# Writing the last norm's result to a packed SBUF tile, so that each store is 128 long runs

## The chip, the cores and the metric

The kernel runs on 8 cores of one Trainium2 chip, as one program that every core executes on its own slice of the sequence. No core waits for another. The metric is the device time of the slowest core, in microseconds (us). The time before is a median of 651.31 us over 3 runs (650.35 to 700.5).

## The reference

One inference step of a trunk of two layers. Each layer is a mixer (a state-space scan in the first, a short gated convolution in the second) and a causal convolutional feed-forward part; each half-layer ends in a residual sum and a layer norm over the 1024 features. Cut to the last steps, which are all that the change touches:

```python
def layer_norm(x, g, b):
    xf = x.astype(jnp.float32)
    mu = jnp.mean(xf, axis=-1, keepdims=True)
    var = jnp.mean(jnp.square(xf - mu), axis=-1, keepdims=True)
    return ((xf - mu) * lax.rsqrt(var + LN_EPS) * g.astype(jnp.float32) + b.astype(jnp.float32)).astype(x.dtype)
...
    f, fb = conv_ffn(h, ffn_buf[i], p['ffn_w_up'][i], p['ffn_conv_w'][i], p['ffn_conv_b'][i], p['ffn_w_down'][i])
    x = layer_norm(ALPHA * x + gate[:, None, :] * f, p['ln_g'][i, 1], p['ln_b'][i, 1])
return x, ...
```

Here x is y of the result: 1024 prompt tokens and 8 decode tokens of 1024 features, float32. Each core owns 128 prompt tokens and 1 decode token, so it stores 129 tokens.

## The kernel before

Features lie on partitions: a tile such as `H` is 128 partitions x 8 chunks (`KC`) x 135 columns (`NT`). Chunk k and partition p are feature 128k + p. The 135 columns are 6 halo tokens (`HALO`), 128 own tokens and 1 decode token; only the last 129 belong to the result.

The weights stream through a ring of SBUF slots in transfers that SyncE (SP) issues, and TensorE works through them in the order S5 mixer, first feed-forward, short convolution, second feed-forward. After each half-layer comes `norm(li)`, which is written once for each engine. For the last one, `norm(3)`:

- TensorE sums the residual `XA` over the features (L633), VectorE (DVE) subtracts the mean in two halves (L1241), ScalarE (ACT) squares them (L823), TensorE sums the squares (L641), ACT and DVE form the inverse deviation (L827, L1246 to L1250), and DVE multiplies the two halves by it (L1254).
- Then gain and bias are applied, one chunk to an instruction: ACT takes the even chunks (L833), DVE the odd ones (L1258), both from `XW` into columns 6 to 134 of `H`. Each instruction raises a semaphore (`s_hk` of ACT, `s_yo` of DVE).
- SP waits for two chunks of each engine, issues the store of chunks 0 to 3 (L353), waits for two more of each, issues the store of chunks 4 to 7, and then waits until all seven stores of the program have landed (`s_out`). That wait is the last thing in the program. Where the trace names it, it stands under L102, a line of the library that ends the program.

The DRAM tensor `yT` is 128 x 8 x 129: a partition's four chunks of one half lie there in one piece of 4 x 516 = 2,064 bytes. In `H` the chunks lie 540 bytes apart and only 516 of them are stored, so a store is 128 x 4 runs of 516 bytes, 264,192 bytes in all, and there are two stores.

Shortly before, SP stores four small tensors (L346 to L349), which are contiguous in SBUF and in DRAM: 128 runs each.

`SCR` is a scratch tile of the first mixer: the planes `YP`, the products `EP`, the temporaries `TMP` and others are views of it. Nothing uses it after that mixer.

Of the kernel before, what the change touches and what calls it, by code (L numbers as in the profile page):

```python
# [21 lines left out]
ACT = mybir.ActivationFunctionType  # L22
# [4 lines left out]
KC = D // 128  # L27
SEQ = 1024
OWN = SEQ // CORES
HALO = 6  # L30
WIN = HALO + OWN
NT = WIN + 1
# [66 lines left out]
def trunk_kernel(nc, xw, xp, cT, wada, bada, win, wring, lam, bT, cS, dT, h0T, ident, pmask, hmask, lnp,  # L99
                 wadat, crow, cwf, cwc, stf, stc, yT, sfin, fb, fst, cb, cst):  # L100
    ctx = ExitStack()
    with ctx:  # L102
# [3 lines left out]
        def sb(name, shape, dt=F32):  # L106
# [6 lines left out]
        XW = sb("XW", [128, KC, NT])  # L113
        XA = sb("XA", [128, KC, NT])
        H = sb("H", [128, KC, NT])
# [28 lines left out]
        SCR = sb("SCR", [128, 8 * QP * NT + 4 * QP * NPOW])  # L144
# [8 lines left out]
        YP = SCR[:, 0:8 * QP * NT].rearrange("p (n i a t) -> p n i a t", n=2, i=4, a=QP)  # L153
        EP = [SCR[:, 4 * QP * NT * n:4 * QP * NT * n + 4 * QP * PB * GC].rearrange("p (i a b x c) -> p i a b x c", i=2, a=QP, b=PB, x=2)
              for n in range(2)]
        PT = SCR[:, 4 * QP * NT:4 * QP * NT + 4 * 2 * NPOW].rearrange("p (i x) -> p i x", i=4)
        V = [TMP[:, i * QP * WIN:(i + 1) * QP * WIN].rearrange("p (a t) -> p a t", a=QP) for i in range(4)]
        W4 = [TMP[:, i * QP * NPOW:(i + 1) * QP * NPOW] for i in range(4)]
# [10 lines left out]
        LNP = sb("LNP", [128, 4, 2, KC])  # L169
# [96 lines left out]
        s_yo = sem("output_half_ready")  # L266
        s_out = sem("outputs_stored")
# [29 lines left out]
        @block.sync  # L297
        def _(sp):
            sp.dma_start(CV[:, :, :], cT).then_inc(s_c, 16)
            sp.dma_start(IDN[:, :], ident).then_inc(s_id, 16)  # L300

            def load_slot(i):
                if WHERE[i][2] is not None:
                    sp.wait_ge(*slot_used(WHERE[i][2]))
                elif i >= S_GLU + NSLOT + 2:
                    sp.wait_ge(s_w, KC)
                elif i >= S_GLU + NSLOT:
                    sp.wait_ge(s_pre, 2 * KC)
                src = wada[ADA_AT.index(i)] if i in ADA_AT else wring[W_AT.index(i)]
                n = D * FILL.get(i, 3)  # L310
                sp.dma_start(slot(i)[:, 0:n], src[:, 0:n]).then_inc(s_ring[WHERE[i][0]], 16)

            def load_win(j):
                if j >= WBUF:
                    sp.wait_ge(s_pre, 2 * (j - WBUF + 1))
                sp.dma_start(WIN_W[:, j % WBUF], win[j]).then_inc(s_win[j % WBUF], 16)

            for i in range(ADA_FIRST):
                load_slot(i)
            sp.dma_start(XW[:, :, :], xw).then_inc(s_x, 16)  # L320
            load_win(0)
            sp.dma_start(BR[:, :, :, :], bT).then_inc(s_br, 16)
            for p in range(2):
                sp.dma_start(HP[:, :, 512 * p:min(512 * (p + 1), 128 * PB)], xp[p][:, :, 0:min(512, 128 * PB - 512 * p)])\  # L324
                    .then_inc(s_xp[p], 16)
            sp.dma_start(CR[:, :, :, :], cS).then_inc(s_cr, 16)
            load_win(1)
            i = ADA_FIRST
            for j in range(KC):
                for n in range(ADA_LOOP[j]):  # L330
                    load_slot(i)
                    i += 1
                if j == 0:
                    for dst, src in ((H0[:, :, :], h0T), (DSK[:, :], dT), (LNP[:, :, :, :], lnp),
                                     (CWF[:, 0], cwf[:, 0]), (CWF[:, 1], cwf[:, 1]), (STF[:, 0], stf[:, 0]),
                                     (STF[:, 1], stf[:, 1]), (CWC[:, :, :], cwc), (STC[:, :, :], stc)):
                        sp.dma_start(dst, src).then_inc(s_cst, 16)
                if j + WBUF < KC:
                    load_win(j + WBUF)
            for i in range(S_GLU, NSLOTS):  # L340
                load_slot(i)
            sp.wait_ge(s_st, 1)
            sp.dma_start(sfin, SF[:, :, :, :]).then_inc(s_out, 16)
            sp.wait_ge(s_prod, 2 * FC + KC)
            sp.wait_ge(s_t, 4 * FC)
            sp.dma_start(fb, FB[:, :, :, :]).then_inc(s_out, 16)  # L346
            sp.dma_start(fst, STF[:, :, :, :]).then_inc(s_out, 16)
            sp.dma_start(cb, CB[:, :, :]).then_inc(s_out, 16)
            sp.dma_start(cst, STC[:, :, :]).then_inc(s_out, 16)  # L349
            for h in range(2):  # L350
                sp.wait_ge(s_yo, 2 * h + 2)
                sp.wait_ge(s_hk, 4 * KC + 2 * h + 2)
                sp.dma_start(yT[:, 4 * h:4 * h + 4, :], H[:, 4 * h:4 * h + 4, HALO:NT]).then_inc(s_out, 16)  # L353
            sp.wait_ge(s_out, 16 * 7)


# [2 lines left out]
        def _(pool):  # L359
# [23 lines left out]
            pool.tensor_tensor(SEL[:, :], IDN[:, 0:2], IDN[:, 32:34], ALU.add)  # L383
            pool.tensor_tensor(PT[:, 0, 0:2], IDN[:, 64:66], IDN[:, 96:98], ALU.add)
            pool.drain()
# [333 lines left out]
        def _(act):  # L719
# [98 lines left out]
            def norm(li):  # L818
                cols = slice(C0[li], NT)
                adas = list(norm_adas(li)) if li < 3 else []  # L820
                for h in range(2):
                    act.wait_ge(s_cent, 2 * li + h + 1)
                    act.activation(Y[:, 4 * h:4 * h + 4, cols], XW[:, 4 * h:4 * h + 4, cols], ACT.Square).then_inc(s_sq, 1)  # L823
                for i in adas[:1]:
                    take_ada(i)
                act.wait_ge(s_var, li + 1)
                act.activation(LT[:, cols], BK[7][:, 256 + C0[li]:256 + NT], ACT.Abs_reciprocal_sqrt, bias=EPST[:, :]).then_inc(s_sd, 1)  # L827
                for i in adas[1:2]:
                    take_ada(i)
                for k in range(KC):  # L830
                    act.wait_ge(s_xn, 2 * li + k // 4 + 1)
                    if li == 3 and k % 2 == 0:
                        act.activation(H[:, k, HALO:NT], XW[:, k, HALO:NT], ACT.Identity, bias=LNP[:, 3, 1, k:k + 1],  # L833
                                       scale=LNP[:, 3, 0, k:k + 1]).then_inc(s_hk, 1)
                    elif li < 3:
                        if k == 0 and li:
                            act.wait_ge(s_lc, li + 1)
                        act.activation(H[:, k, own], XW[:, k, own], ACT.Identity, bias=LCB[:, li + 1, k, 0:1],  # L838
                                       scale=LCG[:, li + 1, k, 0:1]).then_inc(s_hk, 1)
                        if k % 2:  # L840
                            for i in adas[2 + k // 2:3 + k // 2]:
                                take_ada(i)
                for i in adas[6:]:
                    take_ada(i)
# [34 lines left out]
        def _(dve):  # L879
            ts, tt, stt = dve.tensor_scalar, dve.tensor_tensor, dve.scalar_tensor_tensor  # L880
            fence = dve.drain
            M, A, S_ = ALU.mult, ALU.add, ALU.subtract
# [351 lines left out]
            def norm(li):  # L1234
                c0 = C0[li]
                cols = slice(c0, NT)
                adas = list(norm_adas(li)) if li < 3 else []
                dve.wait_ge(s_mean, li + 1)
                for h in range(2):
                    ks = slice(4 * h, 4 * h + 4)  # L1240
                    tt(XW[:, ks, cols], XA[:, ks, cols], bc(BK[7][:, cols].unsqueeze(1), [128, 4, NT - c0]), S_).then_inc(s_cent, 1)  # L1241
                if 0 < li < 3:
                    factors(li + 1)

                dve.wait_ge(s_sd, li + 1)
                stt(VT[:, cols], BK[7][:, 256 + c0:256 + NT], EPS, LT[:, cols], A, M)  # L1246
                fence()
                stt(VT[:, cols], VT[:, cols], -0.5, LT[:, cols], M, M)
                fence()
                stt(VT[:, cols], VT[:, cols], 1.5, LT[:, cols], A, M)  # L1250
                fence()
                for h in range(2):
                    ks = slice(4 * h, 4 * h + 4)
                    tt(XW[:, ks, cols], XW[:, ks, cols], bc(VT[:, cols].unsqueeze(1), [128, 4, NT - c0]), M).then_inc(s_xn, 1)  # L1254
                fence()
                if li == 3:
                    for k in range(1, KC, 2):
                        ts(H[:, k, HALO:NT], XW[:, k, HALO:NT], LNP[:, 3, 0, k:k + 1], LNP[:, 3, 1, k:k + 1], M, A).then_inc(s_yo, 1)  # L1258
                    return
                halo_and_decode(li + 1)  # L1260
                for i in adas:
                    take_mod(i)
                for k in range(KC):
                    ts(XA[:, k, cols], XW[:, k, cols], LNA[:, li, 0, k:k + 1], LNA[:, li, 1, k:k + 1], M, A)
                fence()
# [203 lines left out]
```

## Time and profile before

| | |
|---|---|
| median of 3 runs | 651.31 us (650.35 to 700.5) |
| the profiled execution, its own time | 654.71 us |
| its span, first to last instruction of the slowest core (core 3) | 652.9 us |
| spans of the eight cores | 644.8 to 652.9 us |
| TensorE busy on core 3 | 597.0 us, 91% of the span |
| the two stores of y on core 3, issue to landing | 7.7 to 9.2 us |
| SP's last wait on core 3 | 8.7 us |

The profiled execution took 1.8 us more than the span of its slowest core, and 3.4 us more than the median of the runs. A view of the profile shows one core; where nothing else is said it is core 3. "Landing" is the moment when the semaphore of a transfer has reached its count. "SPq" is SP's own instruction queue. GB/s of a window is what the core's 16 DMA engines moved in it.

### The profile page before, as it was taken

How to read it: one execution, taken by the hardware profiler on the slowest of the kernel's cores; microseconds unless marked ns; L12 is line 12 of the kernel's file. 1: busy time of each engine (PE TensorE's matmuls, PEld its weight loads, DVE VectorE, ACT ScalarE, POOL GpSimd, SP SyncE). 2: the span in 40 equal slices, each digit the busy share in tenths (PEclk: the TensorE clock that was granted, in tenths of full speed). 3: DMA queues.
4: the chain of work that ended last, by engine and by line, in shares of the span. 5: the costliest groups of instructions: out<-in, count | busy, mean ns of one | idle time of the engine just before them, and what ended most of it. 6: DMA issues, size and time to landing. Idle time of an engine off the chain costs nothing.

```text
span 652.9 us, 13481 instructions; the slowest of 8 cores (644.8 to 652.9 us)
## 1 busy us (share of the span) xinstructions
PE 597.0 (91%) x5456; PEld 546.4 (84%) x5456; DVE 345.5 (53%) x1075; ACT 167.4 (26%) x511; POOL 47.2 (7%) x99
## 2 busy tenths in 40 slices
PE   2758997999999999899999999999999999999981
PEld 0337887888898898897999999978999799999981
DVE  5878499799878984824322222253332533223242
ACT  1025221431223223105322222232000522222212
POOL 2292920000000000000000000000000000000000
PEclk9678998997999999899999999999999999999996
DMA  8999437156083938899999878889998878888004
GB/s 225 324 313 322 119 120 226 47 182 221 7 227 83 314 122 234 283 285 333 342 342 339 299 285 295 291 275 333 340 348 302 300 246 295 301 298 292 27 16 33
DMA packets 21054, 156.42 MB, mean 240 GB/s; under 512 B 3840, under 2 KB 6656, under 8 KB 9216
## 3 DMA queue, kind: packets, MB, share of 16 engines
q1 hardware_dynamic: 20416, 155.45, 73.3%
q8 instruction: 43, 0.70, 0.5%
q10 hardware_dynamic: 576, 0.11, 0.1%
q14 instruction: 19, 0.16, 0.1%
HBM read 154.71 MB, written 0.84 MB: 238 GB/s over the span
## 4 chain that ended last, share of the span: by engine, by line
PE 84%; DMA 6%; SPq 3%; issue 2%; DVE 1%; ACT 1%; DVEq 0%
PE bank L657 31%; PE bank L666 14%; PE bank L512 14%; DMA RING<-in_wada 6%; PE bank L446 5%; PE bank L613 5%; PE bank L458 3%; PE bank L555 3%; PE bank L490 2%; PE bank L541 2%; PE bank L633 2%; SPq L324 1%; PE bank L567 1%; PE bank L641 1%; PE bank L526 1%
## 5 line engine op out<-in xcount | busy, mean ns | idle before, releaser
L657 PE MATMUL bank<-H,BIG 128*128 128x135 f32 (+2 forms) x992 | 117.2, 276 | 0.0
L657 PEld LDWEIGHTS bank<-H,BIG 128*128 128x128 f32 x992 | 115.0, 189 | 0.0
L1290 DVE SCALAR_TENSOR_TENSOR T<-bank,CWF,T 128x133 f32<-128x133 f32 (+1 forms) x88 | 27.1, 349 | 143.0 <-ACT FB L857 143.0
L657 PE MATMUL bank<-H,RING 128*128 128x131 f32 (+2 forms) x800 | 94.4, 276 | 1.2 <-ACT H L838 1.2
L657 PEld LDWEIGHTS bank<-H,RING 128*128 128x128 f32 x800 | 92.4, 189 | 1.2 <-issue 1.2
L512 PEld LDWEIGHTS bank<-WIN_W,BIG 128*128 128x128 f32 x784 | 88.6, 192 | 4.4 <-issue 4.4
L512 PE MATMUL bank<-WIN_W,BIG 128*128 128x128 f32 x784 | 90.5, 276 | 0.0
L855 ACT ACTIVATE T<-bank,CWF 128x135 f32<-128x135 f32 (+1 forms) x88 | 40.8, 464 | 111.9 <-PE bank L657 111.9
L446 PE MATMUL bank<-RING,SCP 128*32 128x384 f32 x416 | 43.8, 543 | 17.6 <-DMA RING<-in_wada 16.7
L666 PE MATMUL bank<-GH,BIG 128*128 128x133 f32 (+1 forms) x400 | 49.2, 276 | 0.9 <-DVE GH L1298 0.9
L666 PEld LDWEIGHTS bank<-GH,BIG 128*128 128x128 f32 x400 | 46.9, 191 | 1.1 <-DVE GH L1298 1.1
L458 PEld LDWEIGHTS bank<-SEL,EVA 128*128 128x128 f32 x192 | 25.6, 204 | 21.2 <-issue 11.8
L772 ACT ACTIVATE BIG<-bank,PM 128x128 f32<-128x128 f32 x56 | 16.3, 369 | 92.5 <-PE bank L512 83.3
L446 PEld LDWEIGHTS bank<-RING,SCP 128*32 128x32 f32 x416 | 12.1, 115 | 32.0 <-issue 24.9
L666 PE MATMUL bank<-GH,RING 128*128 128x129 f32 (+1 forms) x304 | 37.4, 276 | 0.9 <-DVE GH L1298 0.9
L666 PEld LDWEIGHTS bank<-GH,RING 128*128 128x128 f32 x304 | 35.6, 191 | 1.1 <-DVE GH L1298 1.1
L458 PE MATMUL bank<-SEL,EVA 128*128 128x2 f32 x192 | 27.1, 259 | 8.8 <-issue 5.1
L859 ACT ACTIVATE T<-T 128x133 f32<-128x133 f32 (+1 forms) x44 | 13.8, 314 | 60.8 <-DVE T L1294 60.5
L729 ACT ACTIVATE EVA<-bank 128x384 f32<-128x384 f32 x32 | 15.7, 490 | 52.9 <-PE bank L446 52.9
L1294 DVE SCALAR_TENSOR_TENSOR T<-bank,CWF,T 128x132 f32<-128x132 f32 (+1 forms) x88 | 27.0, 349 | 3.3
L1151 DVE TENSOR_TENSOR_SCAN SCR<-RHO,S,SCR 128x134 f32<-128x134 f32 x64 | 25.7, 474 | 0.6
L490 PE MATMUL bank<-H,WIN_W 128*128 128x135 f32 x128 | 19.9, 315 | 3.4 <-DVE H L1017 3.4
(246 smaller groups left out, 722.3 us busy)
## 6 DMA issues: line engine op xcount, KB each, us to landing
BIG<-in_wring SPq DMA_DIRECT2D x32, 1536.0 KB, 11.0
RING<-in_wring SPq DMA_DIRECT2D x27, 1536.0 KB, 9.0
RING<-in_wada SPq DMA_DIRECT2D x26, 1536.0 KB, 12.2
BIG<-in_wada SPq DMA_DIRECT2D x6, 1536.0 KB, 9.4
WIN_W<-in_win SPq DMA_DIRECT2D x8, 512.0 KB, 4.2
BIG<-in_xp SPq DMA_DIRECT2D x1, 2048.0 KB, 21.7
BIG<-in_xp SPq DMA_DIRECT2D x1, 1536.0 KB, 25.8
BIG<-in_wring SPq DMA_DIRECT2D x1, 1024.0 KB, 12.3
```

Of the source, the lines that this page charges most:

```text
L446: m = mm(ada_banks(i)[0][32 * q:32 * (q + 1), 0:ADA_N], SCP[:, k, :], slot(ADA_AT[i])[:, ADA_N * k:ADA_N * (k + 1)], start=k < 4, stop=k > ...
L458: m = mm(ada_banks(i)[1][:, 2 * u:2 * (u + 1)], EVA[:, i % 2, 128 * u:128 * (u + 1)], SEL[:, :], start=True, stop=True, skip_group_check=True)
L490: m = mm(BK[2][:, 0:NT], WIN_W[:, j % WBUF, k, :], H[:, k, :], start=k == 0, stop=k == KC - 1)
L512: m = mm(BK[6 + part][:, 128 * i:128 * (i + 1)], HP[:, k, 128 * b:128 * (b + 1)], WIN_W[:, j % WBUF, k, :], start=k == 0, stop=k == KC - 1 ...
L555: m = mm(out.rearrange("p (b c) -> p b c", b=PB), PWT[:, j % 2, pl, q, 64 * g:64 * (g + 1)], UP[:, j % 2, :, ch:ch + GC], start=True, stop ...
L613: m = mm(BK[GLU_BANK[i % 8]][:, 0:NT], slot(S_GLU + i // 3)[:, D * (i % 3) + 128 * k:D * (i % 3) + 128 * (k + 1)], Y[:, k, :], start=k == ...
L657: m = mm(out[:, cols], w[:, 128 * k:128 * (k + 1)], H[:, k, cols], start=k == 0, stop=k == KC - 1, skip_group_check=True)
L666: m = mm(out[:, cols], w[:, 128 * o:128 * (o + 1)], rhs[:, cols], start=first and o % ACC_BANK == 0, stop=last, skip_group_check=True)
L855: act.activation(T[:, c % 2, v, cols], b[:, cols], ACT.Identity, bias=CWF[:, f, 2 * c + v, 3:4], scale=CWF[:, f, 2 * c + v, 2:3])
L1151: dve.tensor_tensor_scan(V[2 * pl + 1][:, a, :], bc(RHO[:, i:i + 1], [128, WIN]), V[2 * pl][:, a, :], S0[:, pl, i:i + 1], M, A)
L1290: stt(R[v][:, c0 + 1:WIN], b[v][:, c0:WIN - 1], w[v][1], R[v][:, c0 + 1:WIN], M, A)
L1294: m = stt(R[v][:, c0 + 2:WIN], b[v][:, c0:WIN - 2], w[v][0], R[v][:, c0 + 2:WIN], M, A)
```

## The change

The last norm's 129 columns of each chunk go to a new view `OUT_Y` of the scratch tile `SCR`, in which the chunks lie without gaps: 128 partitions x 8 x 129. ACT writes the even chunks and DVE the odd ones, as before, with the same semaphores, and the two stores read from it. No instruction is added, removed or moved, and no wait is. Each store is now 128 runs of 2,064 bytes that are contiguous on both sides, with the same 264,192 bytes going to the same addresses of `yT`.

```diff
+        OUT_Y = SCR[:, 0:KC * (OWN + 1)].rearrange("p (k t) -> p k t", k=KC)
...
-                sp.dma_start(yT[:, 4 * h:4 * h + 4, :], H[:, 4 * h:4 * h + 4, HALO:NT]).then_inc(s_out, 16)
+                sp.dma_start(yT[:, 4 * h:4 * h + 4, :], OUT_Y[:, 4 * h:4 * h + 4, :]).then_inc(s_out, 16)
...
-                        act.activation(H[:, k, HALO:NT], XW[:, k, HALO:NT], ACT.Identity, bias=LNP[:, 3, 1, k:k + 1],
+                        act.activation(OUT_Y[:, k, :], XW[:, k, HALO:NT], ACT.Identity, bias=LNP[:, 3, 1, k:k + 1],
...
-                        ts(H[:, k, HALO:NT], XW[:, k, HALO:NT], LNP[:, 3, 0, k:k + 1], LNP[:, 3, 1, k:k + 1], M, A).then_inc(s_yo, 1)
+                        ts(OUT_Y[:, k, :], XW[:, k, HALO:NT], LNP[:, 3, 0, k:k + 1], LNP[:, 3, 1, k:k + 1], M, A).then_inc(s_yo, 1)
```

## Rows read from the trace of the kernel before

**Rows 1.** Spans: each core's time, first to last instruction, and granted TensorE clock.

```profile
core 0: 647.5 us, clock 0.973
core 1: 651.2 us, clock 0.963
core 2: 650.6 us, clock 0.977
core 3: 652.9 us, clock 0.958
core 4: 651.5 us, clock 0.957
core 5: 651.7 us, clock 0.968
core 6: 649.6 us, clock 0.966
core 7: 644.8 us, clock 0.971
```

**Rows 2.** Chain of waits, last piece: start us, us, what ran.

```profile
642.82 0.51 DVE H L1258 x2
```

**Rows 3.** Timeline, last rows: start us, us, engine, line, operation, count, idle before.

```profile
641.54 1.66 ACT L833 ACTIVATE H<-XW,LNP 128x129 f32<-128x129 f32 x4 [2.04 <-DVE XW L1254]
642.21 1.12 DVE L1258 TENSOR_SCALAR H<-XW,LNP 128x129 f32<-128x129 f32 x4
642.85 0.94 SPq L353 DMA_DIRECT2D out_yT<-H  x2
```

**Rows 4.** Line L353 on core 3: issue ns, first and last start; landings.

```profile
L353 SPq DMA_DIRECT2D out_yT<-H x2: 392/410/427, 642.8 to 643.4; - x2
...
DMA to landing us min/median/max: 7.7/8.4/9.2
```

**Rows 5.** SP's last wait, cores 0 to 7 in order: total us, times, longest.

```profile
SPq L102 <- DMA out_yT<-H: 5.7, 1, 5.7
SPq L102 <- DMA out_yT<-H: 6.0, 1, 6.0
SPq L102 <- DMA out_yT<-H: 7.6, 1, 7.6
SPq L102 <- DMA out_yT<-H: 8.7, 1, 8.7
SPq L102 <- DMA out_yT<-H: 9.8, 1, 9.8
SPq L102 <- DMA out_yT<-H: 10.0, 1, 10.0
SPq L102 <- DMA out_yT<-H: 5.0, 1, 5.0
SPq L102 <- DMA out_yT<-H: 4.8, 1, 4.8
```

**Rows 6.** DMA issues, two stores: count, KB each, median us to landing.

```profile
out_yT<-H SPq DMA_DIRECT2D x2, 258.0 KB, 8.4
out_fb<-FB SPq DMA_DIRECT2D x1, 132.0 KB, 1.8
```

**Rows 7.** Windows, core 3, tail: ..., granted clock, DMA share, GB/s.

```profile
643.75:644.25 0.50, 0.00 (x0) 0.00 (x0) 0.00 (x0) 0.00 (x0) 0.00 (x0) 0.50 0.89 245
644.75:645.75 1.00, 0.00 (x0) 0.00 (x0) 0.00 (x0) 0.00 (x0) 0.00 (x0) 0.50 1.32 57
646.75:647.75 1.00, 0.00 (x0) 0.00 (x0) 0.00 (x0) 0.00 (x0) 0.00 (x0) 0.50 1.15 57
```

**Rows 8.** Windows of core 6 in its two stores, same columns.

```profile
644.25:645.25 1.00, 0.00 (x0) 0.00 (x0) 0.00 (x0) 0.00 (x0) 0.00 (x0) 0.50 1.02 284
646.25:647.25 1.00, 0.00 (x0) 0.00 (x0) 0.00 (x0) 0.00 (x0) 0.00 (x0) 0.50 0.69 54
```

**Rows 9.** Tile SCR, TensorE's group that reads it last: ns, first and last start.

```profile
L567 PE MATMUL bank<-SCR,CD x256: 276/278/304, 115.6 to 273.4; 128*32 128x135 f32 x128
```

## The prediction

> **What bounds the kernel now.** I read the spans of the cores first. They lie between 644.8 and 652.9 us [rows 1], so a change counts only as far as it shortens whichever core is then last; I must work out all eight. TensorE is busy for 91% of the span, but that is no guide here, because the change sits behind TensorE's last instruction. So I went to the end of the program. The chain of waits ends in DVE's L1258 at 643.3 us [rows 2], and the timeline shows SP's two stores as the last instructions that start, at 642.8 and 643.4 us [rows 3, 4]. The span ends at 652.9 [rows 1]. What fills the 9 us in between is in no engine's busy time: it is SP's last wait, for the stores to land, 8.7 us on core 3 and 4.8 to 10.0 us over the cores [rows 5]. Nothing else runs then. Every microsecond taken from that wait is a microsecond off that core's span.
>
> Next, why two stores of 258 KB need so long. The store of `FB`, 132 KB in 128 runs of 1,056 bytes, landed in 1.8 us [rows 6], so neither the issue nor the receipt is slow in itself. The windows show the shape of the stall: on core 3 the engines move 245 GB/s in the first half microsecond and then 57 GB/s, still 57 two microseconds later, with a DMA share above 1, which means that the engines are not idle but their transfers are stuck [rows 7]. On core 6 it is 284 GB/s for a full microsecond and 54 GB/s at the end [rows 8]. The waits also go in neighbours: 5.7 and 6.0, 7.6 and 8.7, 9.8 and 10.0, 5.0 and 4.8 us for cores 0 and 1, 2 and 3, 4 and 5, 6 and 7 [rows 5]. So I read it as something that takes in a certain amount quickly and then drains slowly, and that two neighbouring cores share. The drain at 57 GB/s is a fifth of the first rate. In runs it is 57,000 / 516, or about 110 runs per us and core. My theory is that the drain is paid per run, not per byte. A partition's four runs adjoin in `yT`, at addresses that are multiples of 4 bytes and of little more; the trace does not show what is done at such a seam, only that something is slow.
>
> **The change, part by part.**
>
> Runs. Two stores go from 1,024 runs to 256, with the same bytes to the same addresses. If the drain is paid per run, 256 runs need 256 / 110 = 2.3 us where 1,024 needed 9.3, and the bytes at the first rate need 528,384 / 284,000 = 1.9 us [rows 8]. The two are nearly equal, so the slow phase would hardly show and I price the store by the fast rate.
>
> The landing. `FB`'s 135,168 bytes are 0.48 us of its 1.8 us at 284 GB/s, so 1.3 us are issue and receipt [rows 6, 8]. A y store of 264,192 bytes is then 1.3 + 0.93 = 2.25 us alone. The second is issued 0.5 us after the first [rows 4] and finds 0.93 - 0.5 = 0.43 us of it ahead: 2.7 us. SP's wait starts 0.5 us after the second issue (9.2 us to landing against a wait of 8.7 [rows 4, 5]), so the wait becomes 2.2 us. Its lower bound is that the landing is as `FB`'s, 1.8 us, a wait of 1.3 us; its upper bound is that nothing is won. I take 2.2 because `FB` is the nearest row: same queue, same direction, 128 runs as well, and issued only some 12 us earlier.
>
> The cores. Span less wait of rows 5 plus 2.2 gives 644.0, 647.4, 645.2, 646.4, 643.9, 643.9, 646.8 and 642.2 us for cores 0 to 7 [rows 1, 5]. Core 1 is last then, not core 3, whose own gain is 6.5 us. The slowest goes from 652.9 to 647.4: **5.5 us less**. With the lower bound, 1.3 us, core 1 ends at 646.5, 6.4 us less.
>
> The writes. ACT's four and DVE's four instructions keep their shapes, 128x129 from 128x129, and their inputs; only the output's address changes, from 540k + 24 bytes to 516k bytes from the start of its tile, in both cases a multiple of 4 that is no multiple of 8 for odd k. They take 1.66 and 1.12 us in all [rows 3]. I price the new address at nothing. The upper bound is that DVE's four become as slow as ACT's at the same shape, 1.66 - 1.12 = 0.54 us on the path [rows 2, 3]; for a gain I see no source, since input and length stay.
>
> The new tile. `SCR` is read last by TensorE at 273.4 us [rows 9], 368 us before the first write at 641.5 [rows 3], so the view brings no wait, and there is none in the diff. Nobody but the store reads `H` after the last hidden product. SP issues as many instructions in the same order, and the issue itself, 0.41 us [rows 4], stays or shrinks; shrinking could win at most the 0.4 us of the second one, and I count nothing.
>
> The sum is against the profiled execution: 654.71 - 5.5 = 649.2 us. That execution stands 3.4 us over the median of the runs, 651.31; the same 5.5 us from the median gives **645.8 us**, my forecast.
>
> **A rule against it.** The rows show that runs of 516 bytes move at 284 GB/s at first and at 57 later [rows 7, 8]. The Trainium skill, page "DMA: Bandwidth & Descriptors", section Specifications, puts the smallest transfer for line rate at 512 bytes. A run of 516 bytes is already above that, so by that rule longer runs would win nothing. The trace agrees in the first microsecond and not in the ones behind it. What it would make of the time is the first rival.
>
> **The rivals.**
>
> 1. The drain is paid per byte, by where the data goes and by the neighbour's traffic, and not per run. For it: the fast phase shows no cost of short runs, and neighbours suffer together [rows 5, 8]. Against it: the slow rate is a fifth of the fast one on the same path, and nothing else writes then. The waits stay, and so does the time: 651.3 us. To this belongs that the transfer is still cut into short pieces in spite of the contiguous tile, with the same time. Chances 0.14 and 0.03.
>
> 2. The drain gets cheaper, but only by part: what is paid per run is half of it. The wait falls halfway to 2.2 us, on core 3 to 5.45 and on core 1 to 4.1. Core 3 would end at 649.7 and core 1 at 649.3, so 3.2 us less: 648.1 us. For it: the addresses and the neighbour stay as they are, and both can have a share in the drain. Chance 0.14.
>
> 3. Slower: long runs meet the slow rate from the start. With 128 / 16 = 8 runs per engine and store, four times as long, an engine that is stuck in one run has more bytes stuck with it, and the quick first stretch could go. If all 528,384 bytes went at 54 to 57 GB/s, the roughly 190 KB that now pass in the first 0.8 us (245 GB/s [rows 7]) would take 3.4 us instead: 2.6 us more, 653.9 us. It decides from the point where the mean rate from first issue to landing is under the present 528,384 bytes in 9.7 us (642.85 to 652.6 [rows 3, 4]), 54 GB/s. Against it: `FB`'s runs of 1,056 bytes are twice as long as y's now, and landed quickly [rows 6]. Chance 0.05.
>
> **How the numbers follow.** Forecast 0.60; rival 1 0.17 with both its parts, rival 2 0.14, rival 3 0.05; 0.04 for an execution whose cores lie quite differently. The forecast's own range goes from 644.9 (lower bound of the wait) to 646.7 (0.54 us for the writes, and 2.3 us of draining in place of 1.9), and some 1.7 us either way, half of the 3.4 us between the profiled execution and the median: 643.2 to 648.4, which takes in rival 2. To leave out no more than 2 in 10 the range has to hold rival 1 too, with a little behind it: **643.2 to 652.0 us**. Two per cent, about what a measurement of this kernel can tell from no change, is 13 us. The longest wait in rows 5 is 10.0 us, so no case here reaches it on either side: faster 0.02, within 2% 0.95, slower 0.03, mostly from cores that lie differently.
>
> **What would show it.** Right: the stores appear as `out_yT<-SCR`, with 768 transfers fewer in the page's count of DMA packets and those under 2 KB fewer by 1,024; their landing at 2 to 3 us; SP's last wait near 2.2 us on every core, with the differences between pairs gone; windows at 250 GB/s or more and no stretch at 57. Rival 1: long runs, and the waits still 5 to 10 us in pairs. Rival 2: waits of 3.5 to 6 us, with a slow stretch that is shorter. Rival 3: under 100 GB/s in the first half microsecond. The instructions of L834 and L1259 should keep 1.66 and 1.12 us. What would make the forecast wrong with the mechanism right is the skew of the cores: if the last core is one that waited only 5 us, as cores 6 and 7 did, 2.8 us are to be had and not 5.5.

## The result and the profile after

The changed kernel takes 0.9938 of the time before (95% interval 0.9919 to 0.9957): 0.62% less, 4.0 us of 651.31 (2.8 to 5.3 by the interval), which puts it at 647.3 us. The forecast was 645.8 us, 5.5 us less, in a range of 643.2 to 652.0. By the bound of two per cent this is no change; the interval says that the gain is there and small. (In the profiled execution cores 0 and 1 ran at a lower granted clock, 0.921 and 0.934, and are read for the tail only; the ratio leaves such executions out.)

The view of the spans, for the changed kernel:

```profile
core 0: 667.9 us, clock 0.921
core 1: 665.1 us, clock 0.934
core 2: 642.7 us, clock 0.966
core 3: 645.3 us, clock 0.979
core 4: 643.9 us, clock 0.968
core 5: 643.7 us, clock 0.973
core 6: 645.2 us, clock 0.971
core 7: 641.6 us, clock 0.965
```

Cores 2 to 7 end at 641.6 to 645.3 us; the prediction had 642.2 to 646.8 for these six. Next, SP's last wait, cores 0 to 7 in order (total us, times, longest), to be laid beside [rows 5]:

```profile
SPq L102 <- DMA out_yT<-SCR: 2.1, 1, 2.1
SPq L102 <- DMA out_yT<-SCR: 1.9, 1, 1.9
SPq L102 <- DMA out_yT<-SCR: 1.9, 1, 1.9
SPq L102 <- DMA out_yT<-SCR: 1.9, 1, 1.9
SPq L102 <- DMA out_yT<-SCR: 2.8, 1, 2.8
SPq L102 <- DMA out_yT<-SCR: 2.9, 1, 2.9
SPq L102 <- DMA out_yT<-SCR: 1.9, 1, 1.9
SPq L102 <- DMA out_yT<-SCR: 1.9, 1, 1.9
```

The wait was 4.8 to 10.0 us and is 1.9 to 2.9; the mean over the cores falls from 7.2 to 2.2 us. The rest of the tail of core 3 answers to [rows 3, 4, 7]: the last rows of its timeline, then the store's line (issue in ns, first and last start; landings), then two windows of its stores (the last two columns are DMA share and GB/s):

```profile
640.82 1.65 ACT L834 ACTIVATE SCR<-XW,LNP 128x129 f32<-128x129 f32 x4 [2.05 <-DVE XW L1255]
641.48 1.12 DVE L1259 TENSOR_SCALAR SCR<-XW,LNP 128x129 f32<-128x129 f32 x4
642.12 0.84 SPq L354 DMA_DIRECT2D out_yT<-SCR  x2
```

```profile
L354 SPq DMA_DIRECT2D out_yT<-SCR x2: 332/332/332, 642.1 to 642.6; - x2
...
DMA to landing us min/median/max: 2.1/2.2/2.3
```

```profile
643.00:643.50 0.50, 0.00 (x0) 0.00 (x0) 0.00 (x0) 0.00 (x0) 0.00 (x0) 0.50 1.01 376
643.50:644.50 1.00, 0.00 (x0) 0.00 (x0) 0.00 (x0) 0.00 (x0) 0.00 (x0) 0.50 0.82 316
```

The reader is to see four things. ACT and DVE write to the new address in 1.65 and 1.12 us, as before. The issue of a store costs 0.33 us and not 0.41. The stores move at 376 GB/s from the start, not at 245, and show no slow stretch: the second window, in which they end, still has 316. They land in 2.1 to 2.3 us and not in 7.7 to 9.2. The page's count of packets changes as the diff says, 768 fewer in all and 1,024 fewer in the class under 2 KB; this is the line of before, then that of after:

```profile
DMA packets 21054, 156.42 MB, mean 240 GB/s; under 512 B 3840, under 2 KB 6656, under 8 KB 9216
```

```profile
DMA packets 20286, 156.42 MB, mean 234 GB/s; under 512 B 3840, under 2 KB 5632, under 8 KB 8448
```

### The profile page after: what moved, and what is told of

The parts are those of the page before. It is cut to its first block, busy times and chain, and to the rows that moved or that the text cites. A ratio compares the mean times of both kernels' runs of the same rounds, so it can differ in the third digit from the quotient of the medians.

```text
span 667.9 us, 13481 instructions; the slowest of 8 cores (641.6 to 667.9 us)
## 1 busy us (share of the span) xinstructions
PE 624.3 (93%) x5456; PEld 569.0 (85%) x5456; DVE 346.4 (52%) x1075; ACT 167.4 (25%) x511; POOL 47.2 (7%) x99
## 4 chain that ended last, share of the span: by engine, by line
PE 83%; issue 7%; POOL 4%; POOLq 3%; DVE 1%; ACT 1%; DVEq 0%
PE bank L658 31%; PE bank L513 14%; PE bank L667 14%; PE bank L614 5%; PE bank L447 5%; PE bank L556 3%; PE bank L459 2%; PE bank L491 2%; PE bank L568 2%; PE bank L634 2%; PE bank L542 2%; PE bank L642 1%; PE bank L527 1%; POOLq L370 1%; POOL SCR L366 1%
## 5 line engine op out<-in xcount | busy, mean ns | idle before, releaser
L513 PEld LDWEIGHTS bank<-WIN_W,BIG 128*128 128x128 f32 x784 | 97.9, 209 | 4.9 <-issue 4.9
L513 PE MATMUL bank<-WIN_W,BIG 128*128 128x128 f32 x784 | 99.9, 294 | 0.0
L658 PE MATMUL bank<-H,RING 128*128 128x131 f32 (+2 forms) x800 | 95.9, 279 | 1.2 <-ACT H L839 1.2
L658 PEld LDWEIGHTS bank<-H,RING 128*128 128x128 f32 x800 | 94.0, 192 | 1.2 <-issue 1.2
L447 PE MATMUL bank<-RING,SCP 128*32 128x384 f32 x416 | 47.4, 581 | 15.0 <-DMA RING<-in_wada 14.4
L459 PEld LDWEIGHTS bank<-SEL,EVA 128*128 128x128 f32 x192 | 27.2, 216 | 20.4 <-issue 11.2
L459 PE MATMUL bank<-SEL,EVA 128*128 128x2 f32 x192 | 28.7, 267 | 7.6 <-issue 3.9
L1004 DVE TENSOR_TENSOR MOD<-bank,BADA 128x6 f32<-128x6 f32 x32 | 5.2, 164 | 43.6 <-PE bank L459 42.4
```

The lines of the kernel that those rows point to most:

```text
L447: m = mm(ada_banks(i)[0][32 * q:32 * (q + 1), 0:ADA_N], SCP[:, k, :], slot(ADA_AT[i])[:, ADA_N * k:ADA_N * (k + 1)], start=k < 4, stop=k > ...
L459: m = mm(ada_banks(i)[1][:, 2 * u:2 * (u + 1)], EVA[:, i % 2, 128 * u:128 * (u + 1)], SEL[:, :], start=True, stop=True, skip_group_check=True)
L513: m = mm(BK[6 + part][:, 128 * i:128 * (i + 1)], HP[:, k, 128 * b:128 * (b + 1)], WIN_W[:, j % WBUF, k, :], start=k == 0, stop=k == KC - 1 ...
L658: m = mm(out[:, cols], w[:, 128 * k:128 * (k + 1)], H[:, k, cols], start=k == 0, stop=k == KC - 1, skip_group_check=True)
```

## The experiments

What remains open after this is why the old runs drained so slowly. The prediction said: it is paid per run. Two properties of a run changed together, its length and the addresses where it starts and ends. Every experiment below changes nothing but the store of y, the tile it is read from and the layout it is written to; TensorE's work is untouched. The quantity read is SP's last wait on the eight cores, since it lies behind the last instruction of every other engine. Total times are compared for the last kernel only: 4 us of some 650 are at stake, and the others were made for this wait. The times that the other expectations name are therefore not tested. The four repeats (`again` in the name) ran on another chip than the kernels they repeat.

A run is called ragged at an end that is no multiple of 32 bytes in `yT`. A partition of `yT` has 4,128 bytes, 129 x 32, so the ends can be counted from the layout: before, chunk k starts at 516k. Of the eight chunks seven start ragged (all but the first) and seven end ragged (all but the last): 14 x 128 partitions = 1,792 ragged ends.

| kernel | runs in both stores | bytes each | ragged ends | wait, least to most, us | mean |
|---|---|---|---|---|---|
| before | 1,024 | 516 | 1,792 | 4.8 to 10.0 | 7.2 |
| e1_short_runs | 1,024 | 516 | 1,792 | 5.2 to 8.3 | 6.3 |
| e9_short_again | 1,024 | 516 | 1,792 | 6.4 to 10.1 | 8.3 |
| e5_ragged_apart | 1,024 | 516 | 2,048 | 4.5 to 6.8 | 5.7 |
| e10_ragged_again | 1,024 | 516 | 2,048 | 4.7 to 9.9 | 7.4 |
| e7_units_of_16 | 1,024 | 528 | 1,024 | 3.7 to 7.2 | 5.4 |
| e11_sixteen_again | 1,024 | 528 | 1,024 | 3.8 to 5.8 | 4.7 |
| e2_apart | 1,024 | 516 | 1,024 | 3.3 to 5.7 | 4.6 |
| e12_apart_again | 1,024 | 516 | 1,024 | 4.2 to 6.6 | 5.7 |
| e4_pairs | 512 | 1,032 | 768 | 2.7 to 3.2 | 3.0 |
| e6_units_of_32 | 1,024 | 544 | 0 | 2.5 to 2.9 | 2.7 |
| e3_whole | 1,024 | 576 | 0 | 2.5 to 3.1 | 2.7 |
| after | 256 | 2,064 | 256 | 1.9 to 2.9 | 2.2 |
| e8_long_whole | 256 | 2,112 | 0 | 1.9 to 2.3 | 2.05 |

**The new tile with the old runs** (`e1_short_runs`).

```diff
-        OUT_Y = SCR[:, 0:KC * (OWN + 1)].rearrange("p (k t) -> p k t", k=KC)
+        OUT_Y = SCR[:, 0:KC * NT].rearrange("p (k t) -> p k t", k=KC)[:, :, HALO:NT]
```

> The new tile with the old runs: y goes to the scratch tile, but with a chunk every 540 bytes, so a store is 512 runs of 516 bytes again. Theory (the runs as DRAM sees them cost the drain): everything as before the change, SP's last wait 4.8 to 10 us, alike in neighbouring cores, a stretch near 55 GB/s, time 651 to 653 us. Rival (it was the tile, H against the scratch tile, whatever the runs): waits of 1.9 to 2.9 us and 647 us, as after the change.

Waits of 5.2 to 8.3 us: the tile is not the cause, the runs are.

**Runs set apart in DRAM, starting whole** (`e2_apart`). The tile is `H` again.

```diff
-OUTS = {"yT": (128, KC, OWN + 1), ...
+OUTS = {"yT": (128, KC, 144), ...
-                sp.dma_start(yT[:, 4 * h:4 * h + 4, :], H[:, 4 * h:4 * h + 4, HALO:NT])
+                sp.dma_start(yT[:, 4 * h:4 * h + 4, 0:OWN + 1], H[:, 4 * h:4 * h + 4, HALO:NT])
```

> The old tile H and the old 512 runs of 516 bytes in a store, but in DRAM a chunk starts every 576 bytes, so that no run's end lies beside the next run's start and each starts at a multiple of 64 bytes; 60 bytes between them are not written. Theory in the form of the prediction (the drain is paid per run, about 110 runs per us and core with both neighbours storing): no help, waits of 4.8 to 10 us, 651 to 653 us. Rival seam (paid where two runs share the piece of memory at their border): waits of 1.9 to 3.2 us, 647 us. If it is paid for each ragged end, seam or not: one ragged end for each run in place of two, so waits of 3 to 5.5 us, 648 to 650 us.

3.3 to 5.7 us with the same number of runs of the same length: nearest to the third reading (3 to 5.5), though the upper part lies in the theory's range as well; the second table below sets this kernel beside the one before at like conditions. Two windows of core 3 in its stores, the quick stretch and the slow one (DMA share and GB/s last):

```profile
665.50:666.25 0.75, 0.00 (x0) 0.00 (x0) 0.00 (x0) 0.00 (x0) 0.00 (x0) 0.50 1.08 286
666.50:667.50 1.00, 0.00 (x0) 0.00 (x0) 0.00 (x0) 0.00 (x0) 0.00 (x0) 0.50 1.29 103
```

The slow stretch is still there, at 103 GB/s where [rows 7] have 57, with one ragged end to a run in place of 1.75. Each of these rates is from one core of one execution.

**Short runs that start and end whole** (`e3_whole`).

```diff
-OUTS = {"yT": (128, KC, OWN + 1), ...
+OUTS = {"yT": (128, KC, 144), ...
+        OUT_YW = SCR[:, 0:KC * 145].rearrange("p (k t) -> p k t", k=KC)
+        OUT_Y = OUT_YW[:, :, 0:OWN + 1]
...
+                sp.dma_start(yT[:, 4 * h:4 * h + 4, :], OUT_YW[:, 4 * h:4 * h + 4, 0:144])
```

> Still 512 runs in a store, now of 576 bytes, each starting and ending at a multiple of 64 bytes in DRAM and adjoining the next; they are cut by gaps in SBUF alone. 12% more bytes, of which the last 60 of each run are scrap. Theory per run: waits of 4.8 to 10 us, 651 to 653 us. Rival (ragged ends or seams): waits of 2 to 3.2 us, 647 us. If this is quick, the number of runs is not the cause.

2.5 to 3.1 us on all eight cores, with 1,024 runs and 12% more bytes. This is the run that decides against the prediction's mechanism. The windows of core 5, whose wait is the longest of the eight with 3.1 us, have no slow stretch:

```profile
666.50:667.50 1.00, 0.00 (x0) 0.00 (x0) 0.00 (x0) 0.00 (x0) 0.00 (x0) 0.50 0.96 293
667.50:668.50 1.00, 0.00 (x0) 0.00 (x0) 0.00 (x0) 0.00 (x0) 0.00 (x0) 0.50 0.85 255
```

The runs are cut by gaps of 4 bytes in SBUF here, and start there at multiples of 4 bytes, so neither gaps nor such starts on the SBUF side are what is slow.

**Two chunks to a run** (`e4_pairs`).

```diff
+        OUT_YP = SCR[:, 0:4 * (2 * OWN + 3)].rearrange("p (a x) -> p a x", a=4)
+        OUT_Y = OUT_YP[:, :, 0:2 * OWN + 2].rearrange("p a (b t) -> p a b t", b=2)
...
+                sp.dma_start(yT[:, 4 * h:4 * h + 4, :].rearrange("p (a b) t -> p a (b t)", b=2), OUT_YP[:, 2 * h:2 * h + 2, 0:2 * OWN + 2])
```

> Half the dose: two chunks to a run, so 256 runs of 1,032 bytes in a store, packed in pairs in the scratch tile, adjoining in DRAM. Per run and per seam alike: half of the drain, waits of 2.5 to 5 us, the slow stretch shorter, 649 us. Rival (paid by the share of short runs under some size): either as before, 4.8 to 10 us, or as after, 1.9 to 2.9 us.

2.7 to 3.2 us. This lies in the range for half the dose, but at its quick end. Part of that is chance: in this execution the two cores of every pair issued their first stores 2.5 to 3.7 us apart, and at such a distance the kernels with ragged ends wait least (second table below). There 768 ragged ends in 512 runs waited 2.9 to 3.1 us as the mean of a pair, 1,024 in 1,024 runs 3.5 to 4.6, and 1,792 or more 4.7 to 5.9. Whether the dose works in proportion stays open.

**Which unit, and is it the seam?** Three kernels followed: the runs of the second experiment shifted by 4 bytes (`e5_ragged_apart`), and adjoining runs of 544 and of 528 bytes (`e6_units_of_32`, `e7_units_of_16`).

```diff
 # ragged at both ends, apart, tile H, yT (128, KC, 144)
+                sp.dma_start(yT[:, 4 * h:4 * h + 4, 1:OWN + 2], H[:, 4 * h:4 * h + 4, HALO:NT])
 # units of 32 and of 16 bytes: yT (128, KC, n), n = 136 or 132 words
+        OUT_YW = SCR[:, 0:KC * (n + 1)].rearrange("p (k t) -> p k t", k=KC)
+                sp.dma_start(yT[:, 4 * h:4 * h + 4, :], OUT_YW[:, 4 * h:4 * h + 4, 0:n])
```

> Old tile, 512 runs of 516 bytes in a store, 576 bytes apart in DRAM as in the run with chunks set apart, but shifted by 4 bytes: each run now starts and ends off a multiple of 64 bytes, and still no two runs touch. Theory now (the drain is paid for each end of a run that is no multiple of some unit): twice the ragged ends of that run, so waits of 4.8 to 10 us, as before the change. Rival (a ragged start costs nothing, only a ragged tail): 3.3 to 5.7 us as there. Rival (what is paid is a seam between adjoining runs, counted once, and the 3.3 to 5.7 us of that run had another reason): again 3.3 to 5.7 us.

> 512 runs in a store of 544 bytes each, adjoining in DRAM, cut by gaps in SBUF only; starts and ends are multiples of 32 bytes, every second one no multiple of 64. If the unit that has to be whole is 32 bytes or less: waits of 2.3 to 3.1 us, as with the runs of 576. If it is 64 bytes: half of all ends are ragged, so waits of 3 to 6 us.

> The same with runs of 528 bytes: starts and ends are multiples of 16 bytes, a quarter of them of 64. If the unit is 16 bytes or less: waits of 2.3 to 3.1 us. If it is 32: half of the ends are ragged, 3 to 6 us. If it is 64: three quarters, 4 to 8 us.

Multiples of 32 bytes are enough: 2.5 to 2.9 us. Multiples of 16 are not: 3.7 to 7.2 us, where 3 to 6 was expected for a unit of 32 bytes. Two windows from the middle of the stores of core 6 in each, first the runs of 544 bytes, then those of 528:

```profile
687.75:688.75 1.00, 0.00 (x0) 0.00 (x0) 0.00 (x0) 0.00 (x0) 0.00 (x0) 0.50 0.98 292
688.50:689.50 1.00, 0.00 (x0) 0.00 (x0) 0.00 (x0) 0.00 (x0) 0.00 (x0) 0.50 0.82 268
```

```profile
688.75:689.75 1.00, 0.00 (x0) 0.00 (x0) 0.00 (x0) 0.00 (x0) 0.00 (x0) 0.50 1.14 240
690.25:691.25 1.00, 0.00 (x0) 0.00 (x0) 0.00 (x0) 0.00 (x0) 0.00 (x0) 0.50 1.22 98
```

The second kernel has the same number of runs, 3% fewer bytes, and a stretch at 98 GB/s that the first does not have. A DMA share above 1 with a low rate is the sign of the stall in the windows shown here ([rows 7] too).

The shifted runs gave 4.5 to 6.8 us: above the unshifted ones, which speaks for a price of a ragged start too, but with a mean of 5.7 us under the 7.2 and 6.3 of the adjoining runs. That could have meant that a seam, where two runs share one unit, is worse than two ragged ends apart. Four repeats were to tell:

> The runs of 516 bytes from the new tile a second time, for the spread of the waits: 1,792 ragged ends (off a multiple of 32 bytes), all in 896 seams where two runs share a unit. Theory that a seam is worse than two ragged ends that lie apart: a mean of the eight waits of 6.3 to 7.2 us, over that of the next run. If ragged ends alone count: 5 to 5.7 us, just under the next.

> Runs of 516 bytes apart and shifted by 4 bytes a second time: 2,048 ragged ends, no seam. Theory seam: a mean wait of 5 to 6 us, under that of the run before. Ragged ends alone: the longest waits of the four, 7 to 8 us.

> Runs of 528 bytes a second time: 1,024 ragged ends in 512 seams. Theory seam: a mean wait of 5 to 5.7 us, over that of the next run. Ragged ends alone: the same as the next.

> Runs of 516 bytes that start whole, apart, a second time: 1,024 ragged ends, no seam. Mean wait about 4.5 us by the run before this; theory seam wants it under the run with 528 bytes by about 1 us, ragged ends alone wants the two alike.

With many ragged ends the adjoining runs waited longer again (8.3 against 7.4 us), with half as many the other way round (4.7 against 5.7, after 5.4 against 4.6). So both theories missed: 8.3 us lies over both ranges given for it, 7.4 is not the longest wait of the four, and 4.7 under 5.7 is what neither wanted. One kernel's mean moves by 0.7 to 2.0 us from one execution to the next, and by means alone the seam cannot be judged.

Most of that spread has a source that the traces show: how far apart in time two neighbouring cores issue their first store. These are the store's lines of cores 2, 3, 6 and 7 in the second execution of the shifted runs (issue in ns, first and last start):

```profile
L353 SPq DMA_DIRECT2D out_yT<-H x2: 392/410/429, 639.6 to 640.1; - x2
L353 SPq DMA_DIRECT2D out_yT<-H x2: 393/411/429, 639.6 to 640.1; - x2
L353 SPq DMA_DIRECT2D out_yT<-H x2: 393/412/430, 641.6 to 642.1; - x2
L353 SPq DMA_DIRECT2D out_yT<-H x2: 393/410/428, 646.0 to 646.5; - x2
```

Cores 2 and 3 issue at the same time and wait 9.9 and 9.8 us; cores 6 and 7 issue 4.4 us apart and wait 4.7 and 5.0. This second table takes in every pair of cores in the eleven traces with 1,024 runs. It gives the mean wait of a pair in us, by that distance and by the number of ragged ends:

| first stores apart, us | 1,792, in seams | 2,048, no seam | 1,024, in seams | 1,024, no seam | none |
|---|---|---|---|---|---|
| under 0.5 | 8.7 to 10.1 | 9.0 to 9.9 | 7.2 | 6.6 | 2.9 to 3.0 |
| 0.5 to 1.4 | 7.8 to 8.2 | | 5.8 | 4.7 to 6.5 | 2.6 to 2.7 |
| 1.5 to 2.5 | 5.3 to 6.7 | 6.5 to 6.7 | 4.3 to 4.9 | 4.5 to 5.1 | 2.7 |
| 2.6 and more | 4.9 to 5.9 | 4.7 to 5.9 | 3.7 to 4.0 | 3.5 to 4.6 | |

At like distance runs with seams and runs without wait about alike, so no price of the seam itself is left to see. The two columns headed "no seam" differ in nothing but a shift by 4 bytes in DRAM, with the same tile, run length and number of runs, and in each row that both fill the shifted runs wait longer. So the addresses of the ends in DRAM count by themselves; that a run's length is no multiple of 32 bytes cannot be the whole cause. One reserve: a core's times count from its own first instruction, and that neighbours start together is not shown; what speaks for it is how well the waits follow this distance.

What does hold by the means, too, in all eleven traces: 1,792 and more ragged ends wait 5.7 to 8.3 us in the mean, 1,024 wait 4.6 to 5.7, none with as many runs 2.7.

**The changed kernel without ragged ends** (`e8_long_whole`).

```diff
-OUTS = {"yT": (128, KC, OWN + 1), ...
+OUTS = {"yT": (128, 2, 528), ...
+        OUT_YW = SCR[:, 0:2 * 528].rearrange("p (h x) -> p h x", h=2)
+        OUT_Y = OUT_YW[:, :, 0:4 * (OWN + 1)].rearrange("p h (b t) -> p h b t", b=4)
...
+                sp.dma_start(yT[:, h, :], OUT_YW[:, h, :])
```

> The changed kernel with its 128 long runs per store, each filled up with 48 bytes of scrap to 2,112 bytes, so that all start and end at multiples of 64 bytes in DRAM. Theory (ragged ends): none are left of the 512, so the waits of 1.9 to 2.9 us of the changed kernel become 1.9 to 2.1 on every core, and the time is 0 to 1 us under it, 646 to 647 us, which timing can hardly tell. Rival (what is left of differences comes from bytes and neighbours): 1.9 to 2.9 us as with the change.

1.9 to 2.3 us against 1.9 to 2.9 with the change as it is; the time is 0.9942 of before (0.9912 to 0.9972), which timing cannot tell from the change's 0.9938. The last 256 ragged ends show only where neighbours store at nearly the same time: 2.8 and 2.9 us on cores 4 and 5 of the changed kernel (first stores 0.4 us apart) against 2.1 to 2.3 on the two such pairs here (0.3 and 0.0 us apart). Pairs further apart wait 1.9 to 2.1 us with the ragged ends and 1.9 without. There is no version here that clearly beats the changed kernel.

## Why the prediction held, and where it did not

*The place.* The gain lies in SP's last wait, as the prediction read it from [rows 1 to 5]. On cores 2 to 7 the spans of the two profiled executions differ by 6.45 us in the mean and the waits by 5.43. The 1.0 us between them lies ahead of the wait, where the change touches only the writes (no slower) and the issue of the stores (0.08 us each); it is not explained. The writes kept their 1.65 and 1.12 us, and the new tile brought no wait.

*The size of the wait.* Forecast 2.2 us from `FB`'s landing and the rate of 284 GB/s; measured 2.2 in the mean: 1.9 on five cores, 2.1 on core 0, 2.8 and 2.9 on cores 4 and 5. The rate was mis-sized: long runs move at 376 GB/s, not at 284, and two stores of 528,384 bytes need about 1.4 us at that rate and not 1.9. So the mean agrees partly by luck: five cores wait less than was forecast, and cores 4 and 5 more. The sign that the differences between pairs would be gone failed with these two.

*The mechanism.* This is the step that failed: "the drain is paid per run, not per byte". 1,024 runs of 544 or 576 bytes wait 2.7 us in the mean; it is paid for ends of runs that are no multiple of 32 bytes in DRAM. The prediction came out because the change takes the ragged ends from 1,792 to 256 together with the runs from 1,024 to 256. That is luck: the forecast hit by a term, the number of runs, that is not what was paid. Of rows padded from 516 to 544 bytes it would have expected nothing, and 4.5 us of mean wait go. The mean of 7.2 us splits, by single executions: 4.5 us for the ragged ends (7.2 to 2.7, at 1,024 runs; 3.6 to 5.6 from the 6.3 and 8.3 of the other two executions), 0.5 to 0.7 us for the number of runs (2.7 at 1,024 runs with 5 to 12% more bytes, 2.05 to 2.2 at 256), and 2 us for two stores however they are cut.

*A reading of the windows.* The 54 GB/s of core 6 in [rows 8] was taken as the drain's rate; its DMA share is 0.69, under 1, so part of that window is simply the end of the store. The 57 GB/s of [rows 7] at shares of 1.15 and 1.32 were the drain. It is also not the whole of the stall, as the prediction had it when it put 9.3 us of draining to 1,024 runs: the last microseconds of the wait have hardly any transfers. These are two later windows of core 6 in the kernel before, up to the end of its span, and the last one of core 3 in the changed kernel:

```profile
647.00:648.00 1.00, 0.00 (x0) 0.00 (x0) 0.00 (x0) 0.00 (x0) 0.00 (x0) 0.50 0.06 6
648.00:649.60 1.60, 0.00 (x0) 0.00 (x0) 0.00 (x0) 0.00 (x0) 0.00 (x0) 0.50 0.00 0
```

```profile
644.50:645.30 0.80, 0.00 (x0) 0.00 (x0) 0.00 (x0) 0.00 (x0) 0.00 (x0) 0.50 0.00 0
```

By the single transfers in the traces, the time from the end of the last one to the end of the span is 1.8 to 4.8 us over the cores before, 0.8 to 1.8 after, and 0.8 to 1.3 with runs of 544 and 576 bytes. So ragged ends are paid twice, in a slow stretch and in a longer wait after it.

*The sum.* 5.5 us was forecast and 4.0 measured, in an interval of 2.8 to 5.3 that leaves the forecast just outside. The term was worked out from the one profiled execution, which was itself 3.4 us over the median, and whose last core had waited 8.7 us where the mean was 7.2. How long a core waits depends, by the table above, on how its stores fall against its neighbour's, and that differs from one execution to the next. In an execution of median length the last core may have less wait to lose. The prediction named the skew of the cores as what could make it wrong; how much each core waited in the unprofiled executions cannot be seen, so this part of the explanation is argued and not shown.

*The rivals.* Per byte (rival 1): no; the bytes stayed, or rose by 12%, and the waits fell. But two things that it named, where the data goes and the neighbour's traffic, are what the experiments found, in another form. Half of it per run (rival 2): its time of 648.1 us lies nearer to the measured 647.3 than the forecast does, so the time does not decide; the waits do, 1.9 to 2.9 us where it wanted 3.5 to 6. Slow from the start (rival 3): no; 376 GB/s in the first half microsecond. The rule set against the change, of the Trainium skill's page "DMA: Bandwidth & Descriptors", section Specifications (512 bytes for line rate), is met by the runs of 544 and 576 bytes, which flow, and by those of 528 and 516, which do not. Length was not what separated them, and the measurement decides.

## What to carry to other kernels

Before changing a store at the end of a kernel, look at the wait for its landing, and in the windows for a DMA share above 1 at a low rate, or for no transfers at all while the wait goes on: that is a store that is stuck, and not one that is long. Give every run of a DRAM write a start and an end at multiples of 32 bytes, by the layout of the output if it is free; here, by the means of single executions, runs of 544 bytes had nine tenths of the gain that runs four times as long had (7.2 to 2.7 us against 7.2 to 2.2). An odd row length (here 129 words) is a reason to count the ragged ends wherever it meets DRAM. And one wait of one execution says little where two neighbouring cores store: lay waits side by side only at a like distance in time.

## What the runs showed of the hardware

- A store with ragged ends runs at its full rate for about a microsecond (286 GB/s, 245 on [rows 7]) and then falls to 57 to 103 GB/s in the windows shown. With ends at multiples of 32 bytes there is no such fall at the same number of runs (293 and 292 GB/s). The Trainium skill, page "Collectives: The Full Stack", section "Rules for kernel authors", asks, for collectives, for buffers aligned to 32 bytes, since that prevents a read-modify-write in hardware. The unit agrees with the runs of 544 and 528 bytes; that a read-modify-write is what happens here, no run shows.
- Neighbouring cores (0 and 1, 2 and 3, and so on) wait about alike wherever there is a drain, and the longer, the nearer in time their stores are (8.7 to 10.1 us under 0.5 us apart, 4.9 to 5.9 from 2.6 us on, with 1,792 ragged ends). These are SP's last waits on cores 2 to 7, in order, in the second execution of the shifted runs:

```profile
SPq L102 <- DMA out_yT<-H: 9.9, 1, 9.9
SPq L102 <- DMA out_yT<-H: 9.8, 1, 9.8
SPq L102 <- DMA out_yT<-H: 9.0, 1, 9.0
SPq L102 <- DMA out_yT<-H: 8.9, 1, 8.9
SPq L102 <- DMA out_yT<-H: 4.7, 1, 4.7
SPq L102 <- DMA out_yT<-H: 5.0, 1, 5.0
```

  Three levels, each in two neighbours. Without ragged ends the pairs hardly stand out (2.5 to 2.9 us with runs of 544 bytes). This fits two cores that share the place that drains; no run set the distance by itself.
- The number of runs has a price of its own, but a small one: 293 GB/s with runs of 576 bytes, 376 with runs of 2,064, and 0.5 to 0.7 us of mean wait for 768 runs fewer (with 5 to 12% fewer bytes).
